# Key and query norm weights: from two broadcast loads to one row that TensorE spreads over the partitions

**Profile.** How to read it: one execution, slowest core, us unless ns; L and a number is a source line. 1 busy time by engine, 2 the same in 40 slices (tenths; PEclk the granted TensorE clock), 3 DMA queues, 4 the chain that set the end, 5 groups by cost and what they waited for, 6 DMA issues and landing times.

```text
span 904.1 us, 6348 instructions; the slowest of 8 cores (895.4 to 904.1 us)
## 1 busy us (share of the span) xinstructions
PE 660.2 (73%) x2721; PEld 235.0 (26%) x2721; DVE 213.2 (24%) x217; ACT 98.9 (11%) x153; POOL 14.4 (2%) x25
## 2 busy tenths in 40 slices
PE   1477469999899986779697686665666676766765
PEld 0122113333344532225321321111212122211111
DVE  0011014565685676156411300010001000000001
ACT  1642016001000020223200100000000010000000
POOL 2000000000200000000000000000000000000000
PEclk9867758887787799999999699999999999999999
DMA  8999999999999999999999999999999999999895
GB/s 277 332 347 343 337 301 295 324 326 328 336 332 338 335 339 341 337 337 334 328 350 341 339 345 336 334 345 341 339 337 336 341 335 335 341 340 332 324 340 198
DMA packets 47451, 298.30 MB, mean 330 GB/s; under 512 B 5132, under 2 KB 7096, under 8 KB 20800
## 3 DMA queue, kind: packets, MB, share of 16 engines
q1 hardware_dynamic: 44640, 295.98, 96.5%
q10 hardware_dynamic: 2464, 1.90, 0.8%
q0 software_dynamic: 320, 0.03, 0.0%
HBM read 297.36 MB, written 0.52 MB: 329 GB/s over the span
## 4 chain that ended last, share of the span: by engine, by line
DMA 86%; PE 6%; SPq 4%; DVE 3%; ACT 0%; issue 0%; DVEq 0%; ACTq 0%
DMA stage<-in_w_up 20%; DMA stage<-in_w_ada 20%; DMA stage<-in_w_down 13%; DMA wide<-in_w_ada 12%; DMA stage<-in_w_in 8%; DMA stage<-in_w_out 7%; DMA stage<-in_w_gate 7%; PE PS L1012 4%; SPq L453 3%; PE PS L1034 1%; DVE acc L773 1%; DVE acc_gate L773 1%; PE PS L1234 0%; PE PS L1198 0%; SPq L430 0%
## 5 line engine op out<-in xcount | busy, mean ns | idle before, releaser
L1012 PE MATMUL PS<-stage,h 128*64 128x512 f32 (+1 forms) x768 | 171.7, 573 | 84.3 <-DMA stage<-in_w_up 47.2
L1058 PE MATMUL PS<-stage,xT 128*128 128x512 f32 x320 | 173.1, 711 | 8.3 <-DMA stage<-in_w_in 4.6
L1012 PE MATMUL PS<-stage,hid 128*64 128x512 f32 x336 | 84.3, 626 | 37.8 <-DMA stage<-in_w_down 37.6
L1012 PEld LDWEIGHTS PS<-stage,h 128*64 128x64 f32 x768 | 48.3, 137 | 204.4 <-DMA stage<-in_w_up 78.3
L1058 PEld LDWEIGHTS PS<-stage,xT 128*128 128x128 f32 x320 | 71.7, 226 | 107.5 <-issue 98.6
L1034 PE MATMUL PS<-wide,silp 128*32 128x512 f32 x256 | 51.7, 950 | 38.2 <-DMA wide<-in_w_ada 37.3
L773 DVE SCALAR_TENSOR_TENSOR acc<-stage,sil,acc 128x2048 f32<-128x2048 f32 x30 | 70.6, 2352 | 35.8 <-DMA stage<-in_w_ada 34.4
L978 DVE COPY both<-PS 128x1024 f32<-128x1024 f32 (+1 forms) x3 | 3.4, 1136 | 244.2 <-PE PS L1012 244.2
L1012 PEld LDWEIGHTS PS<-stage,hid 128*64 128x64 f32 x336 | 21.4, 140 | 99.8 <-DMA stage<-in_w_down 70.4
L1012 PE MATMUL PS<-stage,own 128*64 128x384 f32 x128 | 27.0, 547 | 19.2 <-DMA stage<-in_w_in 16.5
L773 DVE SCALAR_TENSOR_TENSOR acc_first<-stage,sil,acc_first 128x2048 f32<-128x2048 f32 x15 | 35.6, 2374 | 21.9 <-DMA stage<-in_w_ada 21.6
(11 more groups left out here) (166 smaller groups left out, 319.5 us busy)
## 6 DMA issues: line engine op xcount, KB each, us to landing
stage<-in_w_ada SPq DMA_DIRECT2D x64, 1024.0 KB, 28.7
stage<-in_w_down SPq DMA_DIRECT2D x42, 1024.0 KB, 20.1
wide<-in_w_ada SPq DMA_DIRECT2D x16, 2048.0 KB, 29.6
stage<-in_w_gate SPq DMA_DIRECT2D x32, 1024.0 KB, 33.9
stage<-in_w_up SPq DMA_DIRECT2D x32, 1024.0 KB, 33.4
stage<-in_w_in SPq DMA_DIRECT2D x32, 768.0 KB, 24.7
stage<-in_w_out SPq DMA_DIRECT2D x16, 1024.0 KB, 33.3
stage<-in_w_gate SPq DMA_DIRECT2D x16, 768.0 KB, 28.9
```

Source lines behind the costliest of these rows:

```text
L1012: last = mm(PS[half_rows(h), bank + b, 0:n], x, w[:, c:c + n], start=start, stop=stop)
L1058: last = mm(PS[:, bank, :], xT[:, k, P * t:P * t + P], w[:, BANK * i:BANK * i + BANK], start=(k == 0), stop=(k == KC - 1))
```

**Timings so far.**

| | us |
|---|---|
| median of 3 runs | 907.44 |
| lowest and highest | 903.1, 907.74 |
| the profiled execution | 906.1 |
| span of its slowest core, core 3 | 904.1 |
| spans of all cores | 895.4 to 904.1 |

**Task.**

```python
h = rms_norm(x, g_mix_pre) * (1 + sc1) + sh1
p = h @ w_in
ka = apply_axial_rope(rms_norm(split_heads(cols(p, OFF_AK, KV_W_A), A_KV_HEADS), k_norm), cos, sin)
qa = apply_axial_rope(rms_norm(split_heads(cols(p, OFF_AQ, A_Q_HEADS * HEAD_DIM), A_Q_HEADS), q_norm), cos, sin)
...
y = jnp.concatenate([oa, ob, oc], axis=-1) @ w_out
x = x + gt1 * rms_norm(y, g_mix_post)
h2 = rms_norm(x, g_ffn_pre) * (1 + sc2) + sh2
x = x + gt2 * rms_norm(swiglu(h2, w_gate, w_up, w_down), g_ffn_post)
```

**Patch.** kgain and qgain are no longer loaded to 128 partitions from memory. GpSimd's queue loads the two rows of 128 numbers next to each other into partition 0 of a new tile, gain_row, under const_in. After the transposes of the modulation rows, TensorE multiplies a row of ones with gain_row, once for each half of the partitions, into PSUM bank 5, and VectorE copies the 128 x 256 result into the tile kqgain, whose halves are the new kgain and qgain. Two semaphores order this: gains_spread, from TensorE to VectorE, and gains_kept, for which TensorE waits before the units that write bank 5 again. The counts N_CONST and N_TABLE follow.

```diff
--- before.py
+++ after.py
@@ -52,6 +52,7 @@
 B_BANKS = (0, 1, 3, 4)
 A_BANKS = (5, 6, 7, 0, 1, 2)
 COLS_BANK = 4
+GAIN_BANK = 5
 KT_AT = (0, 6 * BANK)
 Q_BANK, C_BANK, Y_BANK, CT_BANK, SUM_BANK, X1_BANK = 3, 0, 2, 4, 4, 6
 GATE_BANK = (6, 0)
@@ -215,6 +216,8 @@
 
         rows = sb("rows", [P, 2, P], R_RAWB + 8192)
         row = sb("row", [P, 2, BANK], R_OWN)
+
+        gain_row = sb("gain_row", [P, 2 * P], R_RAWB + 9216)
         xscratch = sb("xscratch", [P, D], R_RAWB)
         xtok = sb("xtok", [P, TT, D], R_X)
         xT = sb("xT", [P, KC, TOK], R_T)
@@ -231,8 +234,8 @@
         sinK = sb("sinK", [P, 4, P], R_X + 43008)
         cosQ = sb("cosQ", [P, P], R_X + 45056)
         sinQ = sb("sinQ", [P, P], R_X + 45568)
-        kgain = sb("kgain", [P, P], R_X + 46080)
-        qgain = sb("qgain", [P, P], R_X + 46592)
+        kqgain = sb("kqgain", [P, 2 * P], R_X + 46080)
+        kgain, qgain = kqgain[:, 0:P], kqgain[:, P:2 * P]
         mask = sb("mask", [P, WIN], R_X + 47104)
         qT = sb("qT", [P, HEADS, OWN], R_T + 24576)
         prob = [sb(f"prob{n}", [P, TOK], R_T + 27648 + 3072 * n) for n in range(2)]
@@ -335,6 +338,8 @@
         x_kept_dve = sem("x_kept_dve")
         row_kept = sem("row_kept")
         row_turned = sem("row_turned")
+        gains_spread = sem("gains_spread")
+        gains_kept = sem("gains_kept")
         mods = sem("mods")
         h_t = sem("h_t")
         own_done = sem("own_done")
@@ -393,8 +398,8 @@
 
         block = ctx.enter_context(nc.Block())
         N_FIRST = 4
-        N_CONST = 3 + 1 + 2 * A_TILES
-        N_TABLE = 9
+        N_CONST = 3 + 2 + 1 + 2 * A_TILES
+        N_TABLE = 7
 
         def half_rows(h):
             return slice(OWN * h, OWN * h + OWN)
@@ -490,6 +495,8 @@
             ld(rows[0:16, 1, :], a["g_mix_pre"].rearrange("(r n) -> r n", n=P))
             ld(rows[16:32, 1, :], a["g_ffn_pre"].rearrange("(r n) -> r n", n=P))
             ld(rows[32:44, 1, :], a["conv_w"].rearrange("t (c n) -> (t c) n", n=P))
+            ld(gain_row[0:1, 0:P], a["k_norm"].rearrange("(o n) -> o n", o=1))
+            ld(gain_row[0:1, P:2 * P], a["q_norm"].rearrange("(o n) -> o n", o=1))
             ld(edge[:], a["edge"])
             sink = a["sink"].rearrange("(o h) -> o h", o=1)
             for j, (heads, _rows) in enumerate(TILES[A_TILES:]):
@@ -580,8 +587,6 @@
             for h in range(2):
                 ld(cosQ[half_rows(h)], a["rope_cos"][OWN0:OWN0 + OWN, :])
                 ld(sinQ[half_rows(h)], a["rope_sin"][OWN0:OWN0 + OWN, :])
-            ld(kgain[:], a["k_norm"].rearrange("(o n) -> o n", o=1).broadcast_to([P, P]))
-            ld(qgain[:], a["q_norm"].rearrange("(o n) -> o n", o=1).broadcast_to([P, P]))
             ld(mask[:], a["mask"])
 
             act.wait_ge(mods, 6)
@@ -824,6 +829,9 @@
                 keep_x(t)
             keep_rows()
             first_mods()
+            dve.wait_ge(gains_spread, 1)
+            dve.wait_ge(x_turned, 4 * TT)
+            nc.vector.tensor_copy(kqgain[:], PS[:, GAIN_BANK, 0:2 * P]).then_inc(gains_kept, 1)
             ada_steps(ADA_AT_COLS)
             dve.wait_ge(ada_sum, 2)
             nc.vector.tensor_tensor(mod2[:].rearrange("p b k -> p (b k)"), PS[:, COLS_BANK, 0:2 * KC], colA[:, 3 * KC:5 * KC],
@@ -842,7 +850,7 @@
             link(normed)
             for h in range(2):
                 head = ks1[:, :, h, :]
-                gained = nc.vector.tensor_tensor(head, head, kgain[:].unsqueeze(1).broadcast_to([P, TT, P]), ALU.mult)
+                gained = nc.vector.tensor_tensor(head, head, kgain.unsqueeze(1).broadcast_to([P, TT, P]), ALU.mult)
             link(gained)
             ada_steps(1)
             for h in range(2):
@@ -1047,6 +1055,10 @@
                 for c in range(4):
                     last = nc.tensor.transpose(PS[:, 6 + b, P * c:P * c + P], row[:, b, P * c:P * c + P], ident[:])
                 last.then_inc(row_turned, 1)
+            pe.wait_ge(x_kept_dve, 2 * TT)
+            for h in range(2):
+                last = mm(PS[half_rows(h), GAIN_BANK, 0:2 * P], ones[0:1, :], gain_row[0:1, :], start=True, stop=True)
+            last.then_inc(gains_spread, 1)
 
             def kv_unit(u, tiles, banks):
                 w = arrived(u)
@@ -1076,6 +1088,7 @@
             for u in range(U_KV, U_A):
                 kv_unit(u, B_TILES, B_BANKS)
             pe.wait_ge(kv_act, 3)
+            pe.wait_ge(gains_kept, 1)
             for u in range(U_A, U_Q):
                 kv_unit(u, range(TT), A_BANKS)
                 if u == U_A:
```

**After the run.** Run time stayed within half a per cent, down by 0.26%.

| | before | after |
|---|---|---|
| median of 20 runs, us | 906.57 | 904.66 |
| lowest and highest | 903.1, 910.37 | 902.0, 907.56 |
| ratio, with its 95% interval | | 0.9974 [0.9963, 0.9985] |
| profiled execution, us | 906.1 | 905.31 |
| spans of the cores | 895.4 to 904.1 | 894.8 to 903.1 |

A ratio of 0.9974 is 2.4 us less, between 1.4 and 3.4 us by the interval; the two medians by themselves are 1.9 us apart. It is inside the 0.5% that was named as no change, and it is also clear of zero and of the 0.66 us that the sum gave. So the range held the time, and a term of the sum was too small, on this chip by a factor of two to five. The rest of this document is about that term.

The account below looks back on a forecast made before the run. The prediction took the kernel to be bound by weight reads; 906.1 - 0.66 = 905.4 us (profiled) and 907.44 - 0.66 = 906.8 (median), with added work at 0, gave a middle of 906.1 us, range 902.0 to 909.0.

Parts of the forecast that it names:

- the sum: Whole kernel: only the two loads' packet time, 0.66 us, comes off; all added work costs 0.
- The bound: Whole kernel: it waits for 297 MB of reads, nearly all weights; the last chain is 86% DMA.
- What is removed: ScalarE's load queue: two broadcast loads, 256 packets and some 32 completions at 36.6 ns over 16 engines, 0.66 us.
- The rival of the stall: Core 3, 130 to 140 us: the dip in DMA rate (hole) goes with the loads, 2.9 us plus 0.66; chance 0.16.
- The rival of the repeated row: Core 3, 120 to 160 us: reading one row 256 times causes the whole dip, 5.7 us; chance 0.06.
- The mask and the queue: ScalarE's queue: it ends 12.6 us earlier, the mask is issued near 102.3 us, worth nothing in itself.
- What is added: GpSimd, TensorE, VectorE: two small loads, two matmuls (0.6 to 1.5 us), a 0.42 us copy and waits, all costing 0.
- The slower rival: Before the key units: matmuls, copy and waits outlast TensorE's 2.07 us idle time, giving 908.4 us; chance 0.12.
- Three marks: Forecast wrong if TensorE lacks idle time, core 3 trails core 2 by over 10 or under 2 us, or rate exceeds 320 GB/s.
- The mark for the stall rival: Core that ends last, 130 to 140 us: a DMA share of 0.95 or more means the hole has gone.
- The estimate of 1.9 us: The two removed loads priced from a Trainium skill page, 0.95 us per 64 KB load, giving 904.2 us instead of 905.4.

Follow-up runs that it names:

- e2_distinct: The kernel before with kgain and qgain loaded in the same place from 128 different rows (the identity matrix) instead of one repeated row; ratio 0.9988.
- e11_apart: The kernel before with kgain's broadcast load in its old place and qgain's issued later, behind ScalarE's last copy of the first group of units; ratio 0.9993.
- e6_four: The kernel before with four broadcast loads instead of two, two more of the key norm row right behind qgain's; ratio 1.0031.
- e4_late: The kernel before with both broadcast loads kept but issued after ScalarE's last copy of the first group of units, some 130 us later; ratio 0.9999.
- e3_gone: The kernel before with both broadcast loads removed and nothing added, keys and queries multiplied with the identity matrix instead; ratio 0.9985.

**Why the prediction was right, and where it was wrong.**

**The bound.** Right: the last chain is 87% DMA after the change, and no engine's wait took the place of the loads.

**What is removed: the term that was mis-sized.** The step was "I take 0.66 us, since the packets of that row are mostly of exactly this kind". It priced the 256 packets by a mean over 1808, of which most were rope packets with an address of their own. By the time of the slowest core, the two loads cost 2.4 us on the first chip and 1.5 and 1.1 us on the others. e2_distinct shows that the kind was not the same: with as many packets of as many bytes and different addresses there is no hole, and the time is that of a kernel without the loads. The count was right, 288 packets fewer; what the price left out is that the two cores of a pair share the memory unevenly while such a load is read.

**The rival of the stall was what happened**, and it got 0.16. The argument against it had two halves. "Core 2 runs the same loads without a hole" was read as an acquittal, and that failed: in every run with the hole one core of a pair has most of it, and with two loads in one place the neighbour moves 368 to 421 GB/s in that time. The other half, that the engines of core 3 stand idle and so the packets' own time cannot be the cause, read that core rightly (42 ns a packet in the hole, and 24 ns in that of e11_apart) and acquits nothing either: the hole comes and goes with the repeated address, whether the packets are recorded as long (212 ns on core 1 of e6_four) or not. How the address does it is not shown, and an uneven spread over the engines, which the prediction named, was neither tested nor ruled out. The rival's price, 2.9 + 0.66 = 3.56 us, was too high; the interval ends at 3.4. It took all of one core's hole for gain, while after the change the two cores share the rate: between 130 and 140 us core 2 went from 319 and 401 GB/s to 296 and 335.

**The rival of the repeated row** named the cause, and priced it as the whole dip from 120 to 160 us. That the repeated address makes the hole is shown by e2_distinct, e4_late and e6_four; that each read of the row is slow is not. The price was wrong: of the 48 GB/s that core 3 lay under the long stretch of the earlier trace rows, 35 came back, and its rate from 125 to 130 us is 304, no better than the 318 of the earlier trace rows.

**The mask and the queue.** Right: it is issued at 102.8 us and nothing became of it.

**What is added.** Right in its prices: 0.65 us for the matmuls, where 0.6 to 1.5 was given, 0.42 for the copy, idle time left behind both, and e3_gone at the same ratio as the change. The slower rival is out. On core 3 the pair ran from 130.02 to 130.67 us, a little ahead of the 130.6 to 132.2 that was named, since the transposes too came half a microsecond earlier.

**The sum and the range.** 906.1 for a measured 904.66, inside 902.0 to 909.0 and inside "no change by over 0.5%". Three marks were set for the forecast being wrong. Two were not met: TensorE has idle time before the units, and core 3 ended 4.4 us behind core 2. The third, a rate over 320 GB/s from 120 to 160 us, was met, with 324; by its own mark the forecast of no effect beyond the packets was wrong, though its number held. That it held is owed to a range wide enough for the stall rival, and not to the mechanism. The mark for the stall rival, a DMA share of 0.95 at 130 to 140 us, was poorly chosen: core 5 before has 0.95 and 0.94 there at 271 and 227 GB/s. The rate tells the hole, the share doesn't.

**The page.** The estimate of 1.9 us from DMA: Bandwidth & Descriptors of the Trainium skill, section Bandwidth, lies among the measured 1.1 to 2.4 us, by chance. The page calls transfers under 64 KB dominated by descriptors, and its 0.95 us for 64 KB is of loads issued by GpSimd on a core whose neighbour is idle. That is not what is at work here: in e2_distinct such loads with different rows cost about as much as none. Another section of that page, Latency and other measured facts, lists copies within the memory whose rows lie a large power of two apart (4 MiB) at 103 GB/s, where a slightly larger distance gives 214, and offers as an unverified inference that the streams then meet in the same channel of the memory. Reads of one and the same row could meet in the same way. That is a guess: the rates here are low too, 121 to 253 GB/s beside such reads, but no run shows where they meet.

**What stays open.** By what mechanism a repeated address makes the hole; why one core of a pair has nearly all of it and which one it will be; and whether it is the reads of one core that count or those of both together. No run separated these. Nor is it settled whether the effect grows in proportion, or whether the gain really differs between the chips: 2.4 us on one and 1.1 to 1.5 on two others have intervals that overlap.

**What to carry to other kernels.**

A broadcast load from memory, the same short row to 128 partitions, can cost several times what its bytes and packets do where the queues are full of weights, as here: load the row once and spread it inside the core, with whatever engine has a gap. When a hole in the DMA rate coincides with one load, look at the neighbour core and at the rate rather than the share. Where the slowest core counts, price the load by what its core loses and not by the mean: here the neighbour had most of it back. Test it by giving the same load different addresses, which takes one line a load. And when a load is moved to test its place, see which semaphore moves with it.

**What the runs showed of the hardware that was not expected.**

- Reads of one row of 512 bytes, 128 times a load: two such loads close together took one core of a pair down to between 186 and 253 GB/s from 135 to 140 us, where the changed kernel has 315 to 335 and e2_distinct 313 to 327; four took it to 121 to 148 at the deepest.
- The packets of the queue that had these reads took 53, 107, 158 and 212 ns on the four cores with the hole of e6_four, where they take 37 with different rows, but 42 and 84 in the holes of cores 3 and 5 of the kernel before, and 24 in the one of e11_apart. A hole does not need long packets.
- The neighbour gains in that time: 368 to 421 GB/s with two such loads. Over all executions of e6_four the last core ended 3.3 us later, the first 2.0 us earlier and the mean 0.5 us later.
- One such load among other short loads left 273 GB/s at the least, and 300 to 313 on four cores from 120 to 160 us, with no time that could be measured; the same load alone on its queue left 192.
